# Opening of a two-block hybrid network: modulation columns in four pieces, six projection blocks summed feature by feature

## The chip, the cores and the metric

The kernel runs on one core of a Trainium2 chip. The metric is the device time of one execution in microseconds (us). The core has five engines that run their own instruction streams and meet at semaphores: PE (matrix products), DVE, ACT and POOL (elementwise work), and SP, which here only issues DMA transfers. ACT can issue DMAs too.

## The reference, cut to what matters

The reference runs a first block (a conditioned mLSTM/S5 hybrid mixer with a convolutional GLU) and then a second one (dilated attention, convolution, cross attention, MLP) on 512 tokens of width 1024, in float32. The change touches the head of the first block:

```
mod = silu(c) @ w_ada + b_ada                      # [6*1024], c is one row of 1024
sh1, sc1, g1, sh2, sc2, g2 = split(mod, 6)
h   = standardize(x) * (1 + sc1) + sh1             # x is [512, 1024]
proj = h @ w_in + b_in                             # split into xm, om, ip, fp, us, ga, gb
... us -> S5 recurrence -> gelu -> w_s5_glu        # S5 branch
... xm -> causal conv -> silu -> q, k; xm -> v; chunked mLSTM over 4 heads
```

`sh1` and `sc1` come from the first two sixths of `w_ada`, 8 MB of the 24 MB. All of `h` hangs on them, and nearly all of PE's work hangs on `h`.

## The kernel before, in words

Features lie on the 128 partitions. `h` is held transposed as eight feature tiles of 128 features by 512 tokens (`KD = 8`), each as a high part `h_hi` and a low part `h_lo` in a rounded float format. A weight block is split the same way into `w_hi` (ACT, a copy of `raw`, L1232) and `w_lo` (POOL, `raw - w_hi`, L2455), in two halves of 128x512 each. One product of a 1024x128 weight block is 24 passes: `w_hi` by `h_hi`, `w_hi` by `h_lo`, and `w_lo` by `h_hi`, for eight features (`product`, L631, L632 and L637). Results go to eight PSUM banks of 128x512; `take` hands them out in two rings and makes PE wait until the bank's last content has been taken away.

The order of every engine's work is written out by hand. `ORDER` lists the weight blocks as PE uses them: four of `us`, eight of `xm`, eight of `om`, `gate`, eight of `gb` and so on. SP loads them in that order into three `raw` buffers (a buffer is free when POOL has made the low part of the block that was in it), and at certain blocks it first issues other transfers: at `("xm", 5)` the eight transfers that regroup the written rows of `us` into `U5`, at `("om", 2)` the eight that fill `toep`, at `("gb", 0)` half of those that write the S5 outputs, at `("gb", 1)` the load of `ysT`. ACT makes high parts ahead through `high_ahead(key)`: it goes on to the last block whose place is already free, and waits for each block's load in turn, before it takes the result of the current product.

The opening before: SP loads constants, x, then the eight row blocks of `w_ada`'s first sixth (1024 columns each, two rows of blocks per transfer), then those of the second sixth, then the first weight blocks. DVE sums most row blocks times `c_act` (L1852, L1854), PE adds the others and turns the sums into columns (`first_columns` L769, `other_columns` L775). Only when both sixths are done does DVE write `mod`, ACT and DVE modulate the eight transposed tiles in PSUM (L1267, L1860) and split them (L1271, L1743), and PE starts `feature_pair_high` on `us` 0 and 1 (L690), then the other blocks one by one. `keep_busy(n)` runs n products on zeros that only hold PE's clock up. A `te.matmul` on plain float32 (keep-busy, columns) shows as two PE instructions.

After that ACT takes the `us` results (L1294, and a DMA each, L1296), DVE prepares the S5 operands (`G5` and `T5` by `times_powers`, L1998 to L2008, products of 128x2304 and 128x2048), and PE's S5 pieces are placed between blocks by `s5_after`: `s5_kernel` after block 4 of xm, `s5_turn` after 6, `s5_inputs` after om 0, `s5_outputs` after om 5. DVE's state recurrence lies between inputs and outputs. Then come `gate`, the turned values (`turn_values`, L758), `gb` 0 to 3 and `head_inputs` 0 to 3 (q and k of the four heads, L909 and L910). ACT's `head_inputs(h)` waits for `ys_ls.all`, since q and k are written over the S5 branch's buffers; the banks that PE needs for heads 2 and 3 are free when ACT has taken heads 0 and 1.

```
def head_inputs(h):                        # ACT
    act.wait_ge(*ys_ls.all)
    for n, dst in enumerate((q_all, k_all)):
        act.wait_ge(*qk_mm[h, n])
        sc.activation(dst[:, h, :], ps_of(("qk", h, n))[:, :], ACT.Copy)...

act.wait_ge(*gemm["gate", 0])              # ACT, gate
for signal_ in ys_rows_out:
    act.wait_ge(*signal_.all)
sc.activation(rows8[0:8, :], ps_of(("gate", 0))[0:8, :], ACT.Copy)...
```

Of the kernel before, what the change touches and what calls it, by code (L numbers as in the profile page):

```python
# [12 lines left out]
P = 128  # L13
# [142 lines left out]
def build(nc, io, out):  # L156
    with ExitStack() as ctx:
# [40 lines left out]
        w_lo = place("w_lo", 18432, [NSPL, BW], F32R)  # L198
        cols = place("cols", 21504, [NCOL])
# [48 lines left out]
        ada_place = [(0, 2 * i, part(buf, 2 * (i % 2) * D, 2, D)) for i, buf in enumerate((flat_xc, flat_xc, flat_xm, flat_xm))]  # L248
        ada_place += [(1, 2 * i, part(buf, at, 2, D)) for i, (buf, at) in enumerate(((usys, 0), (usys, 2 * D), (s5a, 8704)))]
        ada_place += [(1, 6 + i, part(s5a, 8704 + (2 + i) * D, 1, D)) for i in range(2)]  # L250
        ada_rows_at = {(p_, k0 + i): (n, place_[:, i, :]) for n, (p_, k0, place_) in enumerate(ada_place) for i in range(place_.shape[1])}

        ADA_PE = ((1, 3), (1,))
        ada_acc = [grow, scr[:, 0:2, :].rearrange("p a b -> p (a b)")]
# [97 lines left out]
        def feature_blocks(stage, w, c0, n):  # L352
            for m in range(n):
                BLOCKS[stage, m] = [w_cols(w, KD, c0 + m * P)]
# [8 lines left out]
        feature_blocks("us", w_in, OFF_US, US)  # L363
        feature_blocks("xm", w_in, OFF_XM, KD)
# [49 lines left out]
        SLOT = {("mix", 0, 4): 9, ("mix", 0, 6): 10, ("mix", 1, 0): 11, ("mix", 1, 2): 12, ("mix", 1, 4): 3, ("mix", 1, 6): 4, ("fd1", 1, FH - 1): 5, ("fd1", 1, 8): 6, ("ud1", 1, UH - 4): 7, ("ud1", 1, UH - 2): 8}  # L414
        BEFORE, AHEAD, held, turn_ = {}, [], {}, 0
        for key in ORDER:
            if key not in SLOT:
                SLOT[key], turn_ = turn_ % NSPL, turn_ + 1
            BEFORE[key] = held.get(SLOT[key])
            held[SLOT[key]] = key  # L420
# [59 lines left out]
        TAGS = ["x", "hd0", "hd1", "hd2", "hd3", "mem", "m0", "m0n", "m1", "m1n", "m2", "m2n", "f0", "f1", "f", "cv", "w", "c", "z0", "z1", "z2"]  # L480
# [11 lines left out]
        ada_in = [signal(f"ada{i}_in", 1, 16) for i in range(len(ada_place))]  # L492
# [16 lines left out]
        hi_set = signal("w_hi_set", HALVES)  # L509
        lo_made = signal("w_lo_set", HALVES)  # L510
# [30 lines left out]
        h1_sv, h2_sv, cn_sv = stages("turned_biased", h1=range(0, KD, 2), h2=range(0, KD, 2), cn=AT)  # L541
        h1_dv, h2_dv = stages("turned_biased_by_dve", h1=range(1, KD, 2), h2=range(1, KD, 2))
# [218 lines left out]
        def first_columns(part_):  # L761

            ps = take("misc", ("ada", part_), mod_set[part_])
            pe.wait_ge(*c_set.all)
            for kk in ADA_PE[part_]:
                n, rows_ = ada_rows_at[part_, kk]
                pe.wait_ge(*ada_in[n].all)
                for f in range(KD):
                    te.matmul(ps[:, f:f + 1], rows_[:, f * P:(f + 1) * P], c_act[:, kk:kk + 1], start=(kk == ADA_PE[part_][0] and f == 0), stop=False)  # L769

        def other_columns(part_):

            pe.wait_ge(*ada_sum[part_])
            for f in range(KD):
# [1870 lines left out]
```

## Time and profile before

| what | value |
|---|---|
| time, three runs | 1602.12, 1602.23 and 1604.11 us, median 1602.23 |
| span of the profiled execution (first to last instruction) | 1604.7 us |
| PE busy | 1574.8 us, 98% of the span |
| DVE, ACT, POOL busy | 47%, 40%, 42% |
| first product on h starts | 41.95 us |
| six blocks (us 0 to 3, xm 0 and 1) done, xm 2 starts | 77.81 us |

The profile holds no time of its own for the execution beside its span. The span is 2.5 us over the median of the runs and 0.6 us over the longest of them, so a difference worked out in the span is added to the median.

A row of a timeline gives the start and the length of a merged run of instructions, the engine, the line, what was written from what, the count, and in brackets the idle time before it with what ended that. A row of windows gives each engine's busy time in a stretch, the granted clock of PE (1.00 is 2.4 GHz, 0.50 is 1.2 GHz), the share of the DMA engines and GB/s.

### The profile page before, as it was taken

What the parts mean: (1) busy time and instruction counts of PE and PEld (TensorE: products, weight loads), DVE (VectorE), ACT (ScalarE), POOL (GpSimd) and SP (SyncE); (2) the same over time, 40 slices, a digit from 0 to 9 for tenths busy, and PEclk for the clock granted to TensorE, in tenths of its full rate; (3) what the DMA queues carried; (4) which work ended last, traced back from release to release, by engine and by line L of the source; (5) the groups of instructions that cost most, each with busy time, mean ns of one, the idle gap of its engine ahead of it and who ended that gap; (6) DMA issues with size and microseconds to landing.
All of it is one profiled execution on the core that took longest, in us unless ns stands there. A gap on an engine that the chain in (4) does not pass through costs nothing.

```text
span 1604.7 us, 19156 instructions
## 1 busy us (share of the span) xinstructions
PE 1574.8 (98%) x7560; PEld 1289.5 (80%) x7560; DVE 753.8 (47%) x1333; ACT 637.3 (40%) x1145; POOL 680.4 (42%) x518
## 2 busy tenths in 40 slices
PE   7999999999997999999999999999999999999998
PEld 5788867788896888888888887778878888888886
DVE  5999424646586352133308799752442421012203
ACT  3543563453434332233322335672452442224322
POOL 1584233244543544444455464004314444444442
PEclk8999999999999999999999999999999999999999
DMA  9576522278533353333333432002212332333332
GB/s 316 131 114 148 132 79 79 65 224 289 196 92 118 107 171 124 98 101 92 97 123 102 137 105 89 5 14 79 80 39 84 102 103 99 99 93 92 105 94 78
DMA packets 221706, 180.31 MB, mean 112 GB/s; under 512 B 24232, under 2 KB 184360, under 8 KB 221488
## 3 DMA queue, kind: packets, MB, share of 16 engines
q1 hardware_dynamic: 214512, 167.00, 35.8%
q10 hardware_dynamic: 7104, 12.08, 2.2%
q8 instruction: 60, 0.98, 0.2%
q14 instruction: 30, 0.25, 0.1%
HBM read 172.49 MB, written 6.55 MB: 112 GB/s over the span
## 4 chain that ended last, share of the span: by engine, by line
PE 76%; DVE 4%; ACT 2%; POOL 0%; issue 0%; DMA 0%; DVEq 0%; ACTq 0%
PE bank L631 13%; PE bank L632 13%; PE bank L637 13%; PE bank L714 9%; PE bank L713 9%; PE bank L718 9%; PE bank L758 2%; PE bank L1105 1%; PE bank L1076 1%; PE bank L741 1%; PE bank L742 1%; PE bank L743 1%; PE bank L1162 1%; PE bank L967 1%; PE bank L1148 0%; PE bank L1149 0%
## 5 line engine op out<-in xcount | busy, mean ns | idle before, releaser
L2455 POOL TENSOR_TENSOR w_lo<-raw,w_hi 128x512 fp32r<-128x512 f32 (+1 forms) x484 | 646.6, 1360 | 871.6 <-ACT w_hi L1232 871.0
L1232 ACT ACTIVATE w_hi<-raw 128x512 fp32r<-128x512 f32 (+1 forms) x484 | 276.2, 620 | 336.5 <-PE bank L718 255.9
L631 PE MATMUL bank<-h_hi,w_hi 128*128 128x512 f32 x936 | 367.2, 392 | 0.0
L632 PE MATMUL bank<-h_lo,w_hi 128*128 128x512 f32 x936 | 364.3, 389 | 0.0
L637 PE MATMUL bank<-h_hi,w_lo 128*128 128x512 f32 x936 | 250.3, 389 | 0.0
L631 PEld LDWEIGHTS bank<-h_hi,w_hi 128*128 128x128 f32 x936 | 175.7, 188 | 39.0 <-issue 2.4
L632 PEld LDWEIGHTS bank<-h_lo,w_hi 128*128 128x128 f32 x936 | 175.7, 188 | 36.6 <-issue 0.7
L637 PEld LDWEIGHTS bank<-h_hi,w_lo 128*128 128x128 f32 x936 | 175.7, 188 | 36.6
L2282 DVE SCALAR_TENSOR_TENSOR bank<-att_area,cols,bank 128x512 f32<-128x512 f32 x116 | 87.6, 755 | 3.9
L713 PE MATMUL bank<-w_hi,u_hi 128*128 128x512 f32 x224 | 87.1, 389 | 0.0
L714 PE MATMUL bank<-w_hi,u_lo 128*128 128x512 f32 x224 | 87.1, 389 | 0.0
L1815 DVE SCALAR_TENSOR_TENSOR x_tok<-bank,sm,x_tok 128x512 f32<-128x512 f32 x16 | 12.0, 749 | 150.3 <-PE bank L718 79.1
L2407 DVE TENSOR_TENSOR rel<-rel 128x512 f32<-128x512 f32 x32 | 23.1, 722 | 100.8 <-ACT rel L1720 100.8
L718 PE MATMUL bank<-w_lo,u_hi 128*128 128x512 f32 x224 | 68.9, 389 | 0.0
L1834 DVE TENSOR_TENSOR bank<-bank,grow 128x512 f32<-128x512 f32 x24 | 16.6, 691 | 99.9 <-PE bank L718 50.2
L713 PE MATMUL bank<-w_hi,h_hi 128*128 128x512 f32 x160 | 63.1, 395 | 0.0
L714 PE MATMUL bank<-w_hi,h_lo 128*128 128x512 f32 x160 | 62.3, 389 | 0.0
L713 PE MATMUL bank<-w_hi,act_hi 128*128 128x512 f32 x136 | 52.9, 389 | 0.0
L714 PE MATMUL bank<-w_hi,act_lo 128*128 128x512 f32 x136 | 52.9, 389 | 0.0
L2228 DVE TENSOR_SCALAR cv_t<-tmp_f,cols 128x512 f32<-128x512 f32 x22 | 12.0, 546 | 80.8 <-ACT tmp_f L1558 80.8
L718 PE MATMUL bank<-w_lo,h_hi 128*128 128x512 f32 x160 | 49.3, 389 | 0.0
L714 PEld LDWEIGHTS bank<-w_hi,u_lo 128*128 128x128 f32 x224 | 42.1, 188 | 8.7
(439 smaller groups left out, 2639.9 us busy)
## 6 DMA issues: line engine op xcount, KB each, us to landing
raw<-in_w_in SPq DMA_DIRECT2D x57, 512.0 KB, 4.2
raw<-in_w_ffn_up SPq DMA_DIRECT2D x44, 512.0 KB, 3.9
raw<-in_w_up SPq DMA_DIRECT2D x32, 512.0 KB, 4.0
raw<-in_w_down SPq DMA_DIRECT2D x32, 512.0 KB, 3.7
ada_ring<-in_w_ada SPq DMA_DIRECT2D x24, 512.0 KB, 5.8
raw<-in_w_ffn_down SPq DMA_DIRECT2D x20, 512.0 KB, 3.7
raw<-in_w_s_glu SPq DMA_DIRECT2D x16, 256.0 KB, 3.1
raw<-in_w_mlstm_down SPq DMA_DIRECT2D x8, 512.0 KB, 6.7
```

The lines of the kernel that those rows point to most:

```text
L631: te.matmul(ps, wv[0][:, i, :], rh, start=(i == 0), stop=False)
L632: te.matmul(ps, wv[0][:, i, :], rl, start=False, stop=False)
L637: last = te.matmul(ps, wv[1][:, i, :], rh, start=False, stop=(i == kt - 1))
L713: te.matmul(bank[b][:, :], ah, wv[0][:, i, :], start=g == g_first and i == 0, stop=False)
L714: te.matmul(bank[b][:, :], al, wv[0][:, i, :], start=False, stop=False)
L718: last = te.matmul(bank[b][:, :], ah, wv[1][:, i, :], start=False, stop=g == g_last and i == gn - 1)
L758: last = te.transpose(ps[0:s_.shape[1], i * P:i * P + s_.shape[0]], s_, ident[0:s_.shape[0], 0:s_.shape[0]])
L1232: sc.activation(W_HI[SLOT[key]][:, part_], raw[:, RAW_SLOT[key], part_], ACT.Copy).then_inc(*hi_set.up((key, n_)))
L1834: ve.tensor_tensor(z, z, grow[:, s_], ALU.mult).then_inc(*dve.step())
L2282: dve.settle().scalar_tensor_tensor(acc, upad[:, f, j:j + S], w_, acc, ALU.mult, ALU.add).then_inc(*dve.step())
L2407: ve.tensor_tensor(sq, rl, rl, ALU.mult).then_inc(*u_sq.up(m))
L2455: gp_.tensor_tensor(W_LO[s_][:, part_], raw[:, RAW_SLOT[key], part_], W_HI[s_][:, part_].bitcast(F32), ALU.subtract).then_inc(*lo_made.up( ...
```

## The change

`w_ada`'s first two sixths are loaded in four chunks of two features each: 256 shift columns beside 256 scale columns, all eight row blocks. PE makes chunk 0's eight columns alone (32 products of one column); for chunks 1 to 3 DVE sums six row blocks and PE adds the other two. After each chunk the weights of two features for six blocks (us 0 to 3, xm 0 and 1) are loaded into the space of the `raw` buffers, split by ACT and POOL into the space of the `w_hi` and `w_lo` buffers, and PE adds each feature's eighteen passes into six banks as that feature of `h` comes. Transposes go through one bank and the columns through another; ACT writes the modulated tile to `scr` in SBUF, and `h_lo` is made from there. The constants are loaded by ACT's queue. xm 2 and xm 3 are split into other buffers, and S5's pieces, the S5 transfers and ACT's and DVE's work on the S5 outputs are placed later.

```diff
+    def chunk_columns(c):                                         # PE
+        pe.wait_ge(*c_set.all)
+        if c > 0:
+            pe.wait_ge(*mod_set[1, c - 1])
+        for kk in range(ADA_SUMMED if c > 0 else 0, KD):              # ADA_SUMMED = 6
+            pe.wait_ge(*ada_in[c][kk // 4].all)
+            for g in range(4):
+                last = te.matmul(bank[7][:, g:g + 1], ada_chunk[c][:, kk, g * P:(g + 1) * P], c_act[:, kk:kk + 1], ...)
+        if c > 0:
+            pe.wait_ge(*ada_sum["chunk", c])
+            for g in range(4):
+                last = te.matmul(bank[7][:, g:g + 1], ada_acc[c][:, g * P:(g + 1) * P], ones[:, 0:1], ...)
+        last.then_inc(*ada_col.up(("chunk", c)))
+    def open_product(f, between):                                 # PE
+        rh, rl = h_hi[:, f, :], h_lo[:, f, :]
+        pe.wait_ge(*h1_lo[f])
+        pe.wait_ge(*hi_set["open", f])
+        for b, (wh, wl) in enumerate(ws):                             # six banks
+            te.matmul(bank[b][:, :], wh, rh, start=(f == 0), stop=False)
+            te.matmul(bank[b][:, :], wh, rl, start=False, stop=False)
+            if f == KD - 1:
+                ...  # the low pass here, gemm.up(OPEN[b])
+            for work in between.get(b, []):
+                work()
+        if f < KD - 1:
+            pe.wait_ge(*lo_made["open", f, 1])
+            ...  # six low passes
 ...
-            keep_busy(8)
+            keep_busy(14)
+            chunk_columns(0)
+            turn_h1(0)
+            keep_busy(3)
+            for f in range(KD):
+                if f == KD - 1:
+                    open_product(f, {})
+                elif f % 2 == 0:
+                    open_product(f, {1: [lambda: turn_h1(f + 1)]})
+                else:
+                    open_product(f, {3: [lambda: chunk_columns((f + 1) // 2), lambda: turn_h1(f + 1)]})
-            s5_after = {4: [s5_kernel], 6: [s5_turn(0), s5_turn(1)], 8: [s5_inputs], 13: [s5_outputs]}
+            s5_after = {7: [s5_kernel], 10: [s5_turn(0), s5_turn(1)], 12: [s5_inputs], 15: [s5_direct]}
             feature(("gate", 0), ...)
+            s5_outputs()
 ...
+            def open_high(f):                                     # ACT
+                act.wait_ge(*open_in[f // 2 % 2][f // 2, 1])
+                sc.activation(open_w[:, :, f * P:(f + 1) * P], open_raw...[f], ACT.Copy)   # 128x768
+            def h1_high(f):
+                act.wait_ge(*turned["h1", f])
+                act.wait_ge(*mod_set[1, f // 2])
+                sc.activation(scr[:, f % 2, :], bank[6][:, :], ACT.Identity, bias=..., scale=...)
+                act.settle().activation(h_hi[:, f, :], scr[:, f % 2, :], ACT.Copy)
+            open_high(0)
             for f in range(KD):
+                h1_high(f)
+                if f < KD - 1:
+                    open_high(f + 1)
+            high_to(1)                                                # xm 2 and xm 3
             ... # Exp (E9), Sin (pw5)
             for m in range(US):
-                high_ahead("us", m)
                 ... # take us m, DMA of its rows
             for n in range(2 * KD):                                   # xm, om
-                    high_ahead("xm", m)
+                    if ("xm", m) not in OPEN:
+                        high_ahead("xm", m)
             high_ahead("gate", 0)
+            s5_outputs()
             act.wait_ge(*gemm["gate", 0])
 ...
-            ys_gelu(0) ... ys_gelu(3) between values_out and high_ahead("gb", 0)
+            conv_out(2, 4)
             gate_branch(0)
+            conv_out(4, 8)
+            forget_gates()
+            high_ahead("gb", 1)
+            for J in range(US):
+                ys_gelu(J)
             gate_branch(1)
-            forget_gates()
             head_inputs(0)
 ...
+            for f in range(KD):                                   # DVE
+                c = f // 2
+                if f % 2 == 0:
+                    chunk_modulation(c)          # two small adds from bank 7 into mod
+                h1_low(f)                        # h_lo = scr - h_hi
+                if c + 1 < NCHUNK:
+                    chunk_sums(c + 1, 4 * (f % 2), 4 if f % 2 == 0 else ADA_SUMMED)   # 128x512 each
+            dve.wait_ge(*gemm[OPEN[-1]])         # before G5; T5 waits for gemm of xm 3
 ...
+            ... # ys_raw and the low parts of ys: now after the gates' "neg"
+            for k in range(KD):                                   # POOL, before all other low parts
+                pool.wait_ge(*hi_set["open", k])
+                ... # lo of feature k: 128x512 and 128x256
 ...
+            for c in range(NCHUNK):                               # SP, after x
+                ... # chunk c, four transfers of 512 KB (chunk 3 waits for chunk 0's columns)
+                if c >= 2:
+                    sp.wait_ge(*lo_made["open", 2 * (c - 2) + 1, 1])
+                ... # features 2c, 2c+1 of the six blocks
+            s5_matrices()
             for r_, (key, parts) in enumerate(STREAM):
+                if r_ < NRAW:
+                    sp.wait_ge(*lo_made["open", KD - 3 if r_ == 0 else KD - 1, 1])
-                if key == ("om", 2):     # toep
+                if key == ("om", 4):
-                if key == ("gb", 0):     # S5 outputs written
+                if key == ("gb", 2):
-                if key == ("gb", 1):     # ysT loaded
+                if key == ("gb", 3):
```

## Rows read from the trace of the kernel before

**Rows 1.** Windows: busy us by engine, granted clock, DMA share, GB/s

```profile
41.95:77.81 35.86, 35.86 (x152) 29.52 (x153) 34.46 (x57) 18.95 (x27) 19.78 (x10) 0.94 0.48 128
77.81:223.32 145.51, 145.51 (x937) 118.34 (x935) 105.61 (x123) 73.41 (x118) 74.14 (x43) 1.00 0.61 126
16.00:22.60 6.60, 6.45 (x30) 6.37 (x31) 5.15 (x5) 3.63 (x4) 0.00 (x0) 0.50 1.03 413
```

**Rows 2.** Timeline of PE, opening: start, us, line, count

```profile
1.55 9.12 PE L795 MATMUL bank<-scr,ones 128*128 128x512 f32 x16 [1.55 <-DVE scr L1904]
...
15.96 3.57 PE L769 MATMUL bank<-sm,xcT 128*128 128x1 f32 x16 [0.57 <-DMA xcT<-in_w_ada]
...
24.65 1.84 PE L775 MATMUL bank<-ones,grow 128*128 128x1 f32 x16
...
28.61 3.60 PE L795 MATMUL bank<-scr,ones 128*128 128x512 f32 x8
...
41.95 0.76 PE L690 MATMUL bank<-h_hi,w_hi 128*128 128x512 f32 x1 [3.16 <-DVE h_lo L1743]
...
77.81 0.39 PE L631 MATMUL bank<-h_hi,w_hi 128*128 128x512 f32 x1
```

**Rows 3.** Timeline of PE behind gate

```profile
184.11 1.91 PE L758 MATMUL bank<-ident,xmT 128*128 128x128 f32 x16
...
216.36 1.02 PE L909 MATMUL bank<-xcT,grow 128*128 128x512 f32 x2
```

**Rows 4.** Timeline of POOL

```profile
35.65 7.42 POOL L2455 TENSOR_TENSOR w_lo<-raw,w_hi 128x512 fp32r<-128x512 f32 x6 [34.71 <-ACT w_hi L1232]
...
69.44 37.41 POOL L2455 TENSOR_TENSOR w_lo<-raw,w_hi 128x512 fp32r<-128x512 f32 x12 [0.56 <-ACT w_hi L1232]
```

**Rows 5.** Timeline of DVE: one operation on two SBUF operands, twice

```profile
267.19 1.41 DVE L2096 SCALAR_TENSOR_TENSOR branch<-branch,scr 128x512 f32<-128x512 f32 x1
...
277.96 0.69 DVE L2096 SCALAR_TENSOR_TENSOR branch<-branch,scr 128x512 f32<-128x512 f32 x1
```

**Rows 6.** Timeline of ACT, opening and xm

```profile
39.16 0.73 ACT L1267 ACTIVATE bank<-bank,mod 128x512 f32<-128x512 f32 x1
...
47.39 1.28 ACT L1288 ACT_TABLE_LOAD   x1
...
51.22 0.45 ACT L1290 ACTIVATE s5a<-s5a 128x288 f32<-128x288 f32 x1 [0.92 <-DVE s5a L1939]
53.51 1.19 ACT L1294 ACTIVATE usys<-bank,cols 128x512 f32<-128x512 f32 x1 [1.84 <-PE bank L696]
...
88.57 1.15 ACT L1232 ACTIVATE w_hi<-raw 128x512 fp32r<-128x512 f32 x2 [4.43 <-DMA raw<-in_w_in]
```

**Rows 7.** DMA issues: count, KB each, us from issue to landing

```profile
raw<-in_w_in SPq DMA_DIRECT2D x57, 512.0 KB, 4.2
...
us_rows<-usys ACTq DMA_DIRECT2D x4, 256.0 KB, 2.1
```

**Rows 8.** Timeline of SP's and ACT's DMA issues

```profile
76.03 4.89 SPq L2524 DMA_DIRECT2D usys<-us_rows  x8
...
168.87 4.63 ACTq L1334 DMA_DIRECT2D ys_rows<-s5a  x4
...
177.34 0.38 SPq L2546 DMA_DIRECT2D usys<-ys_rows  x1
```

**Rows 9.** Timeline of ACT and DVE behind gate

```profile
187.42 0.57 ACT L1366 ACTIVATE rows<-bank 8x512 f32<-8x512 f32 x1
...
189.31 2.07 ACT L1374 ACTIVATE v_tok<-bank 128x512 f32<-128x512 f32 x4 [1.32 <-issue]
...
192.69 1.11 ACT L1378 ACTIVATE usys<-usys 128x512 f32<-128x512 f32 x1
...
204.66 0.63 ACT L1387 ACTIVATE rows<-rows 4x512 f32<-4x512 f32 x1
...
216.29 0.41 DVE L2087 TENSOR_SCALAR rows<-rows 4x512 f32<-4x512 f32 x1
```

More of the change, by code:

```diff
@@ L246, in build @@
         T5 = [part(flat_xc, 2048 * i, NST, LC, S5G) for i in range(2)]
[L248 to L254, printed above, removed]
+        OPEN = [("us", m) for m in range(US)] + [("xm", 0), ("xm", 1)]
+        NOPEN, NCHUNK, CHUNK = len(OPEN), KD // 2, 2 * P
+        ada_chunk = [part((flat_xm, flat_xc, usys)[c % 3], 0, KD, 2 * CHUNK) for c in range(NCHUNK)]
+        ada_acc = {c: grow[:, 512 * (1 - c % 2):512 * (2 - c % 2)] for c in range(1, NCHUNK)}
+        ADA_SUMMED = 6
+        open_lo = [place("open_lo_a", X + 23040, [4, BW], F32R), place("open_lo_b", X + 14080, [2, BW], F32R)]
+        open_raw = [part(raw[:, :, :].rearrange("p a b -> p (a b)"), 2 * NOPEN * P * i, 2, NOPEN * P) for i in range(2)]
         ys_hi = place("ys_hi", X + 12288, [US, S], F32R)
@@ new lines, in chunk_columns, with turn_h1 @@
+            if c > 0:
+                pe.wait_ge(*ada_sum["chunk", c])
+                for g in range(4):
+                    last = te.matmul(bank[7][:, g:g + 1], ada_acc[c][:, g * P:(g + 1) * P], ones[:, 0:1], start=False, stop=(g == 3))
+            last.then_inc(*ada_col.up(("chunk", c)))
+        def turn_h1(f):
+            pe.wait_ge(*xn_set["x1"])
+            pe.wait_ge(*scale_set["x3"])
+            if f > 0:
+                pe.wait_ge(*h1_lo[f - 1])
+            for t in range(TT):
+                last = te.transpose(bank[6][:, t * P:(t + 1) * P], xn1[:, t, f * P:(f + 1) * P], ident[:, :])
+            last.then_inc(*turned.up(("h1", f)))
@@ L825, in tensor @@
                 transpose(("c5", i), [c_nat[i][:, J, :, :].rearrange("p a b -> p (a b)") for J in range(4)], c_turned[2 * i + 1])
-            for m in range(2, US):
-                feature(("us", m), h_hi, h_lo, h1_ready, us_out[m])
             def s5_kernel():
@@ L2066, in vector @@
                 conv(f)
-            dve.wait_ge(*ys_in.all)
-            for J in range(US):
-                ve.scalar_tensor_tensor(ysT[:, J, :], usT[:, J, :], col("s5_d", J), ysT[:, J, :], ALU.mult, ALU.add).then_inc(*ys_raw.up(J))
             lo, hi = slice(0, H1), slice(32, 32 + H1)
@@ L2087, in vector @@
             dve.settle().tensor_scalar(R(5, lo), R(5, lo), -1.0, None, ALU.mult).then_inc(*gates_dve.up("neg"))
+            dve.wait_ge(*ys_in.all)
+            for J in range(US):
+                ve.scalar_tensor_tensor(ysT[:, J, :], usT[:, J, :], col("s5_d", J), ysT[:, J, :], ALU.mult, ALU.add).then_inc(*ys_raw.up(J))
+            for J in range(US):
+                low_part(ys_hs, J, ys_lo[:, J, :], usT[:, J, :], 1.0, ys_hi[:, J, :], ys_ls)
             def glu(m):
```

215 lines of the change are left out of this document (109 added, 106 removed).

## The prediction

> **What bounds the kernel now.** I read the windows first, the whole span and then the opening. From 77.81 to 223.32 us PE is busy for 145.51 of 145.51 us at the full granted clock [rows 1]: behind the opening nothing ends last but PE's own passes. So a stretch is worth what PE stands idle or slow in it, and every new wait of PE there is paid in full. PE's timeline then shows where it idles: products on h start at 41.95, after a wait of 3.16 us for h_lo, and the six blocks end with xm 2's start at 77.81 [rows 2]. The 35.86 us between have a mean clock of 0.94 [rows 1]; as the only levels are 1.00 and 0.50, 2.15 us were lost to the lower one. Last I read what PE's next banks and weights wait for behind the opening: ACT, POOL and the DMA issues [rows 4 to 9]. Those chains are hidden now; the reader is to see how long each is, because the change moves PE nearer to them.
>
> **The new opening.** Unit prices first. The six blocks are 144 passes of 512 columns. Of 35.86 us I take off 2.15 for the clock and 0.95 for eight transposes (sixteen take 1.91 [rows 3]); 32.8 us remain, 0.228 a pass, 5.47 a block. A one-column product is two instructions, sixteen of them 1.84 us, 0.115 each, and 3.57 us for the same sixteen where the granted clock was 0.50 [rows 1, 2]. Keep-busy passes at the full clock take 3.60/8 = 0.45 [rows 2].
>
> PE's start: sixteen keep-busy instructions end at 10.67 [rows 2], twelve more take 5.4, so 16.1. By then chunk 0 should be there: at 15.96 the kernel before had x and two MB of w_ada [rows 2], the same bytes. Chunk 0's columns are 64 instructions, 7.4 us: 23.4. A transposed tile (0.48) and six keep-busy instructions (2.7) follow: 26.6. Beside them runs the chain modulation, ACT, DVE to h_lo, which took 2.8 us from ACT's 39.16 [rows 6] to PE's 41.95 [rows 2], so it is covered. The loop adds 32.8 us of passes, 7 x 0.48 for tiles, and 72 column instructions for chunks 1 to 3, 8.3: 44.5, and ends at 71.1 if nothing waits.
>
> What waits is DVE. Between two h_lo of an even feature and the next it makes four sums; an operation of that size on two SBUF operands takes 0.69 us, and 1.41 where POOL is in an operation [rows 5]. POOL makes 1.24 (128x512) and about half of that per feature [rows 4]. In turns that is 5 x 0.69 + 1.9 = 5.3 us against PE's 18 x 0.228 + 0.48 = 4.6: 0.7 late, and 1.9 where POOL's next operation also slips in ahead of h_lo. It happens at features 0, 2 and 4. I take the middle, 1.3 x 3 = 3.9 (bounds 0 and 5.7). Odd features hold chunk columns, 2.8 us more of PE, and cover DVE. So the end is at 75.0; the eight transposes that lay ahead of 77.81 come behind it, 0.95. xm 2 could start at 75.95: **1.9 us gained** (5.8 without DVE's delay).
>
> The open point is the clock. It fell in the kernel before while PE ran one-column products and waited (0.50 from 16.0 to 22.6 [rows 1]), by 5.3 us after the keep-busy's end at 10.67; from 24.65 to 28.61 columns and a tile ran at the full clock's price [rows 2]. The new stretch is 7.4 us of columns without a gap. I take the full clock, since no row shows a fall without an idle gap; the other end is a fall near 20.9, with 22 columns, the tile and most of keep_busy(3) at twice the price: 4.8 us more.
>
> **Behind the opening.** Times here are from its end E. xm 2 takes bank 0, which waits for ACT to take us 0. ACT first splits xm 2 and xm 3 (`high_to(1)`), then does Exp and Sin. xm 3's load waits for POOL's low part of feature 7, which ACT and POOL can make during feature 6's product, about 6.4 before E; 4.2 to land [rows 7], 1.15 to split (two halves [rows 6]), 3.4 for Exp and Sin (47.39 to 51.67 less a wait of 0.92 [rows 6]), 1.19 for us 0 [rows 6]: E + 3.5. PE wants the bank at E + 0.95. **Wait 2.5** (0 if the load is not last, 4 if it lands later). Queued behind it on PE is everything.
>
> xm 5 is next. From us 0's taking PE has xm 2 to 4, 16.4 us. ACT takes us 1 to 3 in about 1.6 us each (1.19 and a DMA issue), 4.8; the last rows land 2.4 later [rows 7]; only then does SP issue the eight U5 transfers, and xm 5's load stands behind them: from the first of those issues at 76.03 [rows 8] to ACT's split at 88.57 it took 12.5 us [rows 6]; half a split 0.6. Sum 20.3, **wait 3.9** (2 to 6). ACT cannot help out: `high_ahead("xm", 2)` makes xm 4 to 6 in one go and stands in that wait.
>
> Then POOL. In the kernel before DVE's large S5 products slowed POOL from 1.24 to 3.12 us a half, 6.2 a block [rows 4], against PE's 5.47, but POOL had started ahead. Now DVE's S5 work starts about when the loop ends, xm 5 to 7 meet it with POOL at zero lead, and POOL's fill of `toep` (behind xm 7) comes before om 0. Following the halves: about 1.4 + 0.7 + 0.7 on xm 5 to 7 and 1.7 on om 0, **4.5** (0 to 6.5).
>
> **Behind gate.** Let G be the end of `s5_outputs`. ACT takes the last outputs at G + 1.05; their rows land 8.5 later (168.87 to 177.34 [rows 8]); only then ACT takes gate, and 1.9 later v_tok [rows 9], the first at 0.52: G + 12.0. PE has 1.91 for eight and eight transposes [rows 3] and gb 0, 5.47: G + 7.4. 4.6, and 0.3 because the later tiles then follow ACT's pace: **4.9** (4 to 6). Before, om 6, om 7 and gate lay between and hid this.
>
> Next, `ys_gelu` waits for `ys_raw`, which DVE now makes behind the gates' chain. From G + 12.0 ACT has 3.6 of values, 1.15 of split, six conv outputs (3.5), gb 0 (0.7): 21.0. Forget gates to the negated maximum took 204.66 to 216.70, 12.05 [rows 9]: 33.0. ys_raw 0.75, four gelus with a copy of 0.6 each (1.11 [rows 9]) 6.9, gb 1 0.7, first copy of q 0.6: 42.0. PE wants head 2's bank at: V2 and V3 done at G + 14.0, plus the 23.05 us that lay from there to 216.36 (216.36 - 184.11 - 9.2 [rows 3]) = 37.05. That is 4.9; without POOL beside it DVE's chain is some 2 us shorter, so **4.5** (2 to 7). Head 3 then waits for gb 2, the floors' table load and two copies: **1.5** (0 to 2.5).
>
> **Clock.** Three of these waits (xm 5, values, head 2) leave PE idle over 3 us. The idle of 3.16 at 41.95 came with 2.15 us lost [rows 1, 2]. I charge one of three: **2.1** (0 to 6.5).
>
> **At nothing:** constants on ACT's queue (ACT waits for them anyway; x comes earlier, which DVE's sums cover), the opening's weight loads and SP's waits for POOL (each chunk lands an iteration ahead of its use), S5 pieces three to four blocks later (DVE's S5 chain is later by about as much; were it later still, PE would pay one for one), toep's transfers at om 4. Their bounds are 0 to 3 us together.
>
> **Sum:** -1.9 + 2.5 + 3.9 + 4.5 + 4.9 + 4.5 + 1.5 + 2.1 = +22.0 us, in the profiled execution (span 1604.7). I add it to the median of the runs, 1602.23: **1624.2**.
>
> A rule weighed. Rows 4 and 5 show DVE and POOL holding each other up. The Trainium skill (SBUF — State Buffer, Who interferes with whom) says that a DVE instruction with two SBUF inputs and a GpSimd one that reads SBUF exclude each other for a whole instruction, and that one with a single SBUF input does not contend. By that rule moving h_lo's source from PSUM to scr makes h_lo itself a victim, and the sum stays at +22; without it 3.9 and 4.5 fall out and 13.6 remain.
>
> **Rivals.**
> 1. The clock falls in chunk 0's columns: +4.8, 1629. For it: 0.50 after columns [rows 1]. Against: an idle gap came before.
> 2. DVE and POOL hardly meet (ACT's split may come while DVE rests): -3.9 and -4.5, 1615.8. For it: the order of the two within a feature is my estimate. Against: 3.12 us halves [rows 4].
> 3. Faster: nothing in the loop waits and the chains behind it are shorter than I have them, because ACT, SP and the queues have less beside them. Its place is the loop, its price -5.8; it decides as soon as all waits behind come to less than that: 1596.4 at best. For it: in the rows of before PE has no wait at all there. Against: two of the waits, U5 and the values, are DMA chains with measured lengths.
> 4. Gain and waits cancel, 1602: it needs the same loop and only the values' wait.
>
> **Chances.** Forecast 0.45 (own range 1612 to 1636), rival 1 0.25, rival 2 0.13, rival 4 0.07, rival 3 0.10. What a measurement can tell from no change is 0.2%, 3.2 us. Faster 0.10, same 0.08, slower 0.82. The range 1600 to 1640 leaves out rival 3 and the tails of rival 1, under 2 in 10.
>
> **What would show it.** Six blocks done near 75 and their passes at a granted clock of 1.00 from 26 on; PE idle about 2.5 us ahead of xm 2 with us 0's ACT row as releaser, 4 us ahead of xm 5's first pass with w_hi as releaser and behind it a DMA of raw; POOL rows of 3 us beside xm 5 to 7; PE idle near 5 us ahead of the second eight turned values and ahead of head 2. It is wrong if PE is busy without a break from the opening to head 3, or if the loop takes 60 us instead of 48.

## The result, and the profile after

The changed kernel takes 1639.64 us (median of 4 runs, 1638.62 to 1642.09); the kernel before, on the same chip, 1603.17. The ratio is 1.0223, 95% interval 1.0209 to 1.0236: slower. Forecast were 1624.2 us, 1612 to 1636 for that case, and a range of 1600 to 1640: the median lies 0.36 us inside the range, and two of the four times (1640.55 and 1642.09) lie above it. In the profiled executions the span went from 1604.7 to 1638.7 us, 34.0 more, where the prediction summed 22.0. The times differ by 36.5. In every run with both numbers the time is some 1.8 us above the span, so the profiled execution of the kernel before was some 3.3 us longer than its median, that of the changed kernel 0.9. At the first decay rows, behind q and k of the heads (L961, before L932), the changed kernel is 35.6 us late (259.24 against 223.69), at the end 34.0: the difference arises in the first 260 us.

Windows of the changed kernel, from the start of chunk 0's columns on; the columns are the stretch, its length, busy time of PE, PE's weight loads, DVE, ACT and POOL (with counts), PE's granted clock, DMA share and GB/s:

```profile
16.00:30.31 14.31, 14.31 (x72) 12.28 (x72) 4.52 (x14) 4.25 (x6) 3.42 (x3) 0.64 1.10 353
30.31:79.38 49.07, 49.07 (x246) 41.55 (x245) 27.97 (x35) 19.36 (x27) 22.33 (x18) 0.90 0.49 129
79.38:126.11 46.73, 39.27 (x154) 30.61 (x152) 45.43 (x51) 17.69 (x28) 27.76 (x10) 0.89 0.60 102
126.11:161.00 34.89, 27.98 (x182) 23.51 (x182) 16.60 (x17) 15.25 (x23) 16.62 (x11) 0.85 0.80 154
161.00:220.00 59.00, 55.92 (x493) 48.68 (x491) 42.59 (x83) 16.87 (x27) 15.31 (x13) 1.00 0.33 85
220.00:260.00 40.00, 36.68 (x126) 24.21 (x126) 14.01 (x18) 33.14 (x52) 13.53 (x11) 0.91 0.40 110
```

Read two columns together. Busy PE against the length gives the idle time: none in the opening, 7.5, 6.9, 3.1 and 3.3 us in the four stretches behind it, where the kernel before had 145.51 busy of 145.51 [rows 1]. The clock gives what passes lost: length times (1 - clock) is 5.2, 4.9, 5.1, 5.2, 0 and 3.6 us; before it was 2.15 in the loop [rows 1]. (Ahead of h the kernel before lost another 3.3 us between 16.00 and 22.60 [rows 1].) In the opening PE is never idle, and still loses 10 us.

What PE waited for, up to 320 us (engine, line, what released it: us in total, times, longest):

```profile
PE bank L761 <- ACT s5a L1373: 6.9, 1, 6.9
PE bank L761 <- ACT v_tok L1430: 4.5, 1, 4.5
PE bank L634 <- ACT w_hi L1265: 4.0, 1, 4.0
PE bank L634 <- ACT usys L1348: 2.9, 1, 2.9
PE bank L938 <- ACT usys L1476: 1.6, 2, 1.0
...
PE bank L640 <- POOL w_lo L2524: 0.5, 2, 0.3
PE bank L961 <- ACT usys L1476: 0.3, 1, 0.3
```

Three of these were forecast with their releaser and nearly their size (xm 2 2.9, xm 5 4.0, values 4.5). POOL's and those at heads 2 and 3 (L938) were forecast too, and came smaller; L961 is the bank of the first decay rows. The longest, at the turned S5 values (L761 by L1373), was not. PE's timeline shows them, and what stands behind each:

```profile
15.66 10.35 PE L771 MATMUL bank<-sm,xmT 128*128 128x1 f32 x64
...
26.77 4.11 PE L826 MATMUL bank<-scr,ones 128*128 128x512 f32 x6
...
79.38 1.04 PE L761 MATMUL bank<-ident,s5a 128*128 128x128 f32 x8
83.33 0.50 PE L634 MATMUL bank<-h_hi,tail_m 128*128 128x512 f32 x1 [2.91 <-ACT usys L1348]
86.24 1.69 PE L640 MATMUL bank<-h_hi,tail_m 128*128 128x512 f32 x4
89.61 1.07 PE L640 MATMUL bank<-h_hi,tail_m 128*128 128x512 f32 x4
...
105.58 0.76 PE L634 MATMUL bank<-h_hi,w_hi 128*128 128x512 f32 x1 [4.02 <-ACT w_hi L1265]
109.13 1.91 PE L640 MATMUL bank<-h_hi,w_lo 128*128 128x512 f32 x4
...
144.83 1.91 PE L761 MATMUL bank<-ident,xcT 128*128 128x128 f32 x16
153.65 3.65 PE L761 MATMUL bank<-ident,xcT 128*128 128x128 f32 x16 [6.91 <-ACT s5a L1373]
...
221.44 3.68 PE L761 MATMUL bank<-ident,xmT 128*128 128x128 f32 x16 [4.52 <-ACT v_tok L1430]
```

Chunk 0's 64 column instructions take 10.35 us instead of 7.4: the clock falls near 19. Each long wait is paid twice: four passes take 1.69 or 1.91 us behind it and 1.07 further on, sixteen transposes 3.65 instead of 1.91.

The surprise is read one engine further, in ACT's timeline and in that of SP's DMA issues:

```profile
75.27 1.15 ACT L1265 ACTIVATE tail_m<-raw 128x512 fp32r<-128x512 f32 x2 [0.49 <-DMA raw<-in_w_in]
...
81.81 0.44 ACT L1345 ACTIVATE s5a<-s5a 128x288 f32<-128x288 f32 x1 [2.45 <-DVE s5a L2007]
...
139.32 1.15 ACT L1265 ACTIVATE w_hi<-raw 128x512 fp32r<-128x512 f32 x2 [4.49 <-DMA raw<-in_w_in]
...
150.71 1.15 ACT L1265 ACTIVATE w_hi<-raw 128x512 fp32r<-128x512 f32 x2 [9.66 <-DMA raw<-in_w_in]
...
152.91 2.56 ACT L1373 ACTIVATE s5a<-bank 128x512 f32<-128x512 f32 x5 [0.48 <-ACT scr L1410]
```

```profile
90.17 5.50 SPq L2602 DMA_DIRECT2D usys<-us_rows  x8
95.71 36.20 SPq L2627 DMA_DIRECT2D raw<-in_w_in  x7
134.68 10.14 SPq L2609 DMA_DIRECT2D s5a<-k_rows  x8
144.87 9.43 SPq L2627 DMA_DIRECT2D raw<-in_w_in  x4
```

toep's eight transfers (134.68) now stand ahead of om 4's load. ACT has come to `high_ahead("om", 2)`, which wants that load, and stands 9.66 us in the wait, with the copies of the turned values queued behind it. PE wants those banks. The first two lines belong to xm 2: ACT has split xm 3 by 76.42, then does Exp and Sin (L1345) ahead of us 0, and Sin waits 2.45 us for DVE.

### The profile page after: what moved, and what is told of

It is laid out like the page before. It is cut to its first block, busy times and chain, and to the rows that moved or that the text cites. A ratio compares the mean times of both kernels' runs of the same rounds, so it can differ in the third digit from the quotient of the medians.

```text
span 1638.7 us, 19322 instructions
## 1 busy us (share of the span) xinstructions
PE 1598.0 (98%) x7622; PEld 1306.1 (80%) x7622; DVE 745.0 (45%) x1348; ACT 640.3 (39%) x1146; POOL 678.4 (41%) x522
## 4 chain that ended last, share of the span: by engine, by line
PE 75%; DVE 4%; ACT 2%; POOL 0%; issue 0%; DMA 0%; DVEq 0%; ACTq 0%
PE bank L634 12%; PE bank L635 12%; PE bank L640 12%; PE bank L717 9%; PE bank L716 9%; PE bank L721 9%; PE bank L761 2%; PE bank L1134 1%; PE bank L1105 1%; PE bank L744 1%; PE bank L746 1%; PE bank L745 1%; PE bank L1191 1%; PE bank L996 1%; PE bank L1178 0%; PE bank L1177 0%
## 5 line engine op out<-in xcount | busy, mean ns | idle before, releaser
L2524 POOL TENSOR_TENSOR w_lo<-raw,w_hi 128x512 fp32r<-128x512 f32 (+1 forms) x468 | 618.7, 1346 | 827.0 <-ACT w_hi L1265 826.4
L1265 ACT ACTIVATE w_hi<-raw 128x512 fp32r<-128x512 f32 (+1 forms) x468 | 266.9, 619 | 329.7 <-PE bank L721 255.9
L634 PE MATMUL bank<-h_hi,w_hi 128*128 128x512 f32 x888 | 351.1, 395 | 4.0 <-ACT w_hi L1265 4.0
L635 PE MATMUL bank<-h_lo,w_hi 128*128 128x512 f32 x888 | 347.9, 392 | 0.0
L640 PE MATMUL bank<-h_hi,w_lo 128*128 128x512 f32 x888 | 238.8, 391 | 0.5 <-POOL w_lo L2524 0.5
L634 PEld LDWEIGHTS bank<-h_hi,w_hi 128*128 128x128 f32 x888 | 168.5, 190 | 41.7 <-issue 6.8
L635 PEld LDWEIGHTS bank<-h_lo,w_hi 128*128 128x128 f32 x888 | 168.3, 190 | 35.3 <-issue 0.7
L640 PEld LDWEIGHTS bank<-h_hi,w_lo 128*128 128x128 f32 x888 | 166.9, 188 | 36.8 <-POOL w_lo L2524 2.0
L716 PEld LDWEIGHTS bank<-w_hi,u_hi 128*128 128x128 f32 x224 | 42.1, 188 | 8.8
L721 PEld LDWEIGHTS bank<-w_lo,u_hi 128*128 128x128 f32 x224 | 42.0, 188 | 8.7
```

The lines of the kernel that those rows point to most:

```text
L634: te.matmul(ps, wv[0][:, i, :], rh, start=(i == 0), stop=False)
L635: te.matmul(ps, wv[0][:, i, :], rl, start=False, stop=False)
L640: last = te.matmul(ps, wv[1][:, i, :], rh, start=False, stop=(i == kt - 1))
L716: te.matmul(bank[b][:, :], ah, wv[0][:, i, :], start=g == g_first and i == 0, stop=False)
L721: last = te.matmul(bank[b][:, :], ah, wv[1][:, i, :], start=False, stop=g == g_last and i == gn - 1)
L1265: sc.activation(W_HI[SLOT[key]][:, part_], raw[:, RAW_SLOT[key], part_], ACT.Copy).then_inc(*hi_set.up((key, n_)))
```

## Experiments

The times below are medians, to be held against the changed kernel's 1639.64 us.

**e1: us taken first.**

```diff
             high_to(1)
-            (Exp, Sin)
             for m in range(US): (take us m, DMA of its rows)
+            (Exp, Sin)
```

> ACT takes us 0 to 3 and issues their row DMAs before Exp and Sin; nothing else differs from the changed kernel. Theory (the wait ahead of xm 2 is ACT's own order of work): the idle of 2.91 us at 83.33 goes, and with it the half-clock stretch of 84 to 88 us (1.7 us lost). us 3 is taken 5.6 us earlier, so U5's transfers and the xm 5 load behind them land 5.6 us earlier too, near 99.8, and PE, which comes 4.6 us earlier, waits 2.9 there instead of 4.0. Sum -5.7 us, some 1634. Rival A (DVE and POOL): POOL's low parts of xm 5 to 7, now met with less cover, take some of it back; POOL waits of 2 us or more would show: 1636. Rival B (xm 5's load is bound by something other than U5's place): its wait grows to about 8 us and takes everything back: 1640.

1640.47, ratio 1.0226 (1.0211 to 1.0241). Nothing gained, as rival B had it, but by another way. The waits of PE:

```profile
PE bank L761 <- ACT s5a L1373: 10.1, 1, 10.1
PE bank L761 <- ACT v_tok L1430: 4.5, 1, 4.5
PE bank L634 <- ACT w_hi L1265: 2.7, 1, 2.7
PE bank L640 <- POOL w_lo L2524: 2.7, 8, 0.5
```

The wait at xm 2 is gone and xm 5's is 2.7, both as the theory had it; block k5 (`s5_kernel`, PE's L862) starts at 120.20 instead of 126.11. POOL takes 2.2 of the gain. The rest ends at toep: its transfers are issued at 134.56, where they were at 134.68, and the wait behind them is 10.1 instead of 6.9.

**e2: toep's transfers at om 6.**

```diff
-                if key == ("om", 4):
+                if key == ("om", 6):
```

> SP issues the eight transfers that fill toep at om 6 instead of om 4. Theory (om 4's load stands behind toep's transfers, ACT stands in its wait for that load, and so the banks of the turned S5 values are not taken): the idle of 6.91 us at 153.65 goes, and the half-clock loss of 2.8 us behind it: -9.7 less up to 1.5 for the copies that still pace the second sixteen transposes, some 1631. Rival A: the same wait comes back two blocks later, at om 6 or at the direct S5 products that read toep: ACT idle near 10 us behind a raw load, PE idle 3 to 7 us at 165 to 195, 1637 to 1640. Rival B: the turned values wait for DVE's T5, not for ACT's order: no change in the wait, 1640.

1631.79, ratio 1.0177 (1.0161 to 1.0193): 7.9 less. The wait falls from 6.9 to 0.2 and did not come back at om 6. That om 4's load stood behind toep is shown. POOL waits rose from 0.5 to 3.1 in this run, in which xm 5's load came 2.9 us sooner.

**e3: S5 outputs ahead of gate.**

```diff
-            feature(("gate", 0), ...)
             s5_outputs()
+            feature(("gate", 0), ...)
```

> PE makes the S5 outputs ahead of gate's product instead of behind it. Theory (the values wait for the S5 rows' DMA round trip, which gate's 5.5 us of passes can cover): the idle of 4.52 us at 221.44 falls to under 0.5 and the half-clock loss of 3.0 us behind it goes; DVE's last states (ready at 196.9 in the changed kernel) come 0.2 us after PE: -7.3, some 1632. Rival A: PE now waits for DVE's states for some us ahead of the outputs, and the values' wait is only moved: 1637 to 1640. Rival B: ACT, which takes gate's result only behind the rows, sets the heads' time, and the waits at heads 2 and 3 (1.9 us) grow by what the values' wait loses: 1637.

1634.2, ratio 1.0195 (1.0177 to 1.0213): 5.4 less. The values' wait is gone, with its half-clock stretch; the waits at heads 2 and 3 grew from 1.6 to 3.7. Theory and rival B each hold in part: the DMA round trip was the wait, and 2 us of it had covered the heads.

**e4: passes and columns mixed.**

```diff
-            chunk_columns(0)
+            chunk_columns(0, lambda: keep_busy(1))    # after rows 1, 3 and 5
...
-                    open_product(f, {3: [chunk_columns, turn_h1]})
+                    open_product(f, {0: [columns of row 6], 1: [of row 7], 2: [of the sums], 3: [turn_h1]})
```

> One keep-busy product (two passes of 512 columns, 0.9 us) after each second row of chunk 0's columns, three in all; the columns of chunks 1 to 3 in three lots of eight instructions between the first blocks' passes of the odd features instead of in one stretch. Theory (the clock falls behind a stretch of one-column products with or without an idle gap): granted clock 1.00 from 16 to 30 us, -5.1 + 2.7 = -2.4; the three half-clock stretches at 40, 54 and 67 us go, -5.1; the six blocks end near 71.9 and the time is some 1632. Rival A (the half clock had hidden DVE's four sums): waits for h_lo of about 1.3 us at features 2, 4 and 6 come in its place: 1636. Rival B (the clock falls for another reason): the same losses, and 2.7 us of passes on top: 1642.

1647.58, ratio 1.0274 (1.0259 to 1.0289): 8 us worse. Windows of this kernel:

```profile
15.85:18.50 2.65, 2.65 (x20) 2.17 (x19) 2.17 (x10) 2.11 (x4) 0.00 (x0) 1.00 1.09 352
18.50:20.00 1.50, 1.50 (x14) 1.50 (x13) 0.59 (x1) 0.00 (x0) 1.49 (x1) 0.88 1.10 347
20.00:36.00 16.00, 16.00 (x49) 11.45 (x50) 2.64 (x5) 2.14 (x3) 2.57 (x4) 0.50 0.75 242
56.00:64.00 8.00, 8.00 (x30) 6.65 (x31) 2.99 (x6) 2.14 (x3) 1.80 (x2) 0.57 0.57 100
```

Two 512-column passes among sixteen column instructions don't hold the clock; they stretch the half-clock time to 16 us. In the loop the lots of eight lost nothing at two features of three and 3.4 us at the third. No wait for h_lo came up, so rival A fell. Rival B comes nearest, with larger losses than it had; what lets the clock fall, e7 tells.

**e7: the same sums as 512-column products**.

```diff
-                for g in range(4):
-                    te.matmul(bank[7][:, g:g + 1], ada_chunk[c][:, kk, g * P:(g + 1) * P], c_act[:, kk:kk + 1], ...)
+                te.matmul(bank[7][:, :], ones[:, :], ada_chunk[c][:, kk, :], ...)
```

> The changed kernel, but each four one-column products of the chunks (eight instructions, 0.92 us) are one product of 512 columns (two instructions, 0.9 us) with ones as the weights; it leaves out the weighting by silu(c) and the turning into columns, so only the time counts. Theory (the kind of product lets the clock fall, not the wait or the amount of time): granted clock 1.00 from 16 us to the end of the six blocks, which end near 69.3 instead of 79.4; all behind moves along: 1630. Rival A (the clock falls in this stretch whatever PE does there, as by the load of memory traffic): 0.50 again from 20 to 30 us: 1640. Rival B (DVE's sums, which the half clock hid, hold up h_lo): waits for h_lo of 3.9 us in the loop: 1634.

1632.11, ratio 1.0175 (1.0159 to 1.0191). Windows, and PE's timeline:

```profile
16.00:30.31 14.31, 14.31 (x47) 7.94 (x46) 7.43 (x17) 6.38 (x9) 5.05 (x5) 1.00 1.10 353
26.29:71.09 44.80, 44.80 (x191) 32.83 (x191) 30.14 (x39) 17.95 (x26) 23.06 (x18) 1.00 0.63 173
```

```profile
16.57 7.03 PE L770 MATMUL bank<-xmT,ones 128*128 128x512 f32 x16
...
71.10 1.04 PE L761 MATMUL bank<-ident,s5a 128*128 128x128 f32 x8
```

Same data, same memory traffic (353 GB/s), no idle time in either, and the clock stays at 1.00: the kind of product was the cause, and rival A fell. The edit changes the columns of an instruction and the number of weight loads beside it together (46 for 72 in this window); which of the two counts is not shown. The six blocks end at 71.1, 8.3 us sooner than at 79.38; 7.5 of that reach the end. The theory had 69.3: 1.1 of the 1.8 missing was lost ahead of the loop, most of it because keep-busy ended at 16.73 here and at 15.82 in the changed kernel. No wait for h_lo, so rival B fell too, though with little to spare. DVE, from one h_lo to the next:

```profile
37.56 0.69 DVE L1798 SCALAR_TENSOR_TENSOR h_lo<-scr,h_hi 128x512 fp32r<-128x512 f32 x1 [1.69 <-ACT h_hi L1332]
...
42.20 0.68 DVE L1798 SCALAR_TENSOR_TENSOR h_lo<-scr,h_hi 128x512 fp32r<-128x512 f32 x1
```

**e5: the three mended waits together** (e1, e2 and e3).

> The three edits to waits together: us 0 to 3 taken ahead of Exp and Sin, toep's transfers at om 6, S5 outputs ahead of gate. Theory (alone, the first edit's 5.9 us were given back at toep, which the second now keeps out of the way): the gains add, -5.7 + 2 (POOL) - 7.8 - 5.4 = -17 against the changed kernel, some 1623. Rival (POOL, slowed by DVE's S5 products, paces xm 5 to om 3 whatever comes before): POOL waits of 6 us or more, and the first edit is worth nothing here either: 1627.

1626.08, ratio 1.014 (1.0118 to 1.0162): 13.6 less, where e2 and e3 alone gave 7.9 and 5.4. So the first edit adds nothing that these runs can tell. That is the rival's time, but not its mechanism in full: POOL waits come to 3.6 in nine waits, not to 6, and xm 5 waits 3.2, where it waited 1.1 in e2.

**e6: U5's transfers at xm 7, the fill of toep behind xm 4** (on e5).

```diff
-                if key == ("xm", 5):     # U5
+                if key == ("xm", 7):
...
-            pool_low_to(INDEX["xm", 7])
+            pool_low_to(INDEX["xm", 4])
             gp_.memset(toep, 0.0)...
```

> As the kernel with three waits mended, and U5's transfers issued at xm 7 instead of xm 5, and POOL's fill of toep between xm 4 and xm 5 instead of behind xm 7. Theory (xm 5's load stands behind U5): the wait at xm 5 (2.7 in the kernel with us taken first) and the 1.7 lost to half clock behind it go, -4.4; POOL then meets DVE without the cover that this wait gave it, 3.2 us a half against PE's 2.7, and POOL waits grow from 2.7 to some 4: -3 in all, 1620. Rival A: POOL takes all of it back (waits of 7 us): 1623. Rival B: U5's transfers delay xm 7 instead, by 4 us or more: 1623.

1627.31, ratio 1.0143 (1.0122 to 1.0163): no gain in time, though xm 5's wait is gone and POOL's is 4.2, as forecast. PE's timeline shows where it went, first this kernel, then e5:

```profile
173.03 3.68 PE L893 MATMUL bank<-usys,s5a 128*128 128x64 f32 x32
177.27 5.60 PE L893 MATMUL bank<-usys,s5a 128*128 128x64 f32 x32 [0.56 <-DVE s5a L2117]
182.80 13.92 PE L904 MATMUL bank<-s5a 64*128 64x63 f32 x128
```

```profile
177.67 7.25 PE L893 MATMUL bank<-usys,s5a 128*128 128x64 f32 x64
184.85 7.36 PE L904 MATMUL bank<-s5a 64*128 64x63 f32 x128
```

PE reaches the direct S5 products (L893) 4.6 us earlier, waits 0.56 us for DVE in the midst of these 64-column passes, and runs at 0.50 from just behind the gap to 199 us: 10.2 us for a gap of 0.56. This execution (1629.47 us, mean clock 0.984) is the slowest of the four; the fastest took 1623.77 at 0.990. Over the span these means differ by some 10 us of clock, so the fall seems not to have come, or not whole, every time.

**e8: T5's products left out** (on e1).

> The kernel with us taken first, but DVE fills T5 with zeros instead of making it by its six products of 128x2048; that part of the computation is left out. Theory (POOL, at 3.2 us a half beside DVE's products, paces the raw buffers and so the issue of toep's transfers, which is why the 5.9 us gained ahead of block k5 were given back): POOL halves at 1.25 us from about 108 us on, POOL waits below 1 us instead of 2.7, toep issued near 127 instead of 134.6, the wait at the turned S5 values 3 us or less instead of 10.1: 1630. Rival (toep's issue is set by the written rows of K or by the order of loads): toep issued at 132 or later, a wait of 8 us or more: 1638.

1635.66, ratio 1.0198 (1.0177 to 1.0218): 4.8 less than e1. Behind toep's fill eight POOL halves take 12.45 us instead of 19.03, toep is issued 8.6 us behind k5's start (131.10) instead of 14.4, and the wait is 6.1 instead of 10.1. Neither side's signs came in full. POOL's pace did carry part of e1's gain away, 4.0 of the 10.1 us of wait; xm 5's load came later here (wait 5.4), which blurs the rest.

**e9: fill behind xm 6, S5 inputs after om 3** (on e6).

```diff
-            s5_after = {..., 12: [s5_inputs], ...}
+            s5_after = {..., 11: [s5_inputs], ...}
...
-            pool_low_to(INDEX["xm", 4])
+            pool_low_to(INDEX["xm", 6])
```

> As the kernel with U5 and the fill moved, but POOL's fill of toep stands behind xm 6's low parts (its profile shows POOL idle for 2.4 us ahead of the fill while xm 5 was ready), and PE makes the S5 inputs after om 3 instead of om 4. Theory 1 (an idle gap of 0.56 us among the 64-column passes of the direct S5 products let the clock fall from 178 to 200 us, 10.2 lost; DVE one block earlier takes the gap away): granted clock 1.00 there, -10.8. Theory 2 (POOL, given a lead ahead of DVE's products, keeps it): POOL waits of 4.2 us go. Sum: some 1612. Rival A (the clock falls in 14 us of 64-column passes with or without a gap): 1623. Rival B (POOL waits come back with the same sum further on): 1616.

1620.42, ratio 1.0107 (1.009 to 1.0124): 6.9 less than e6. The same 64-column passes take 7.25 and 7.36 us without a gap, so theory 1 holds and rival A falls. POOL waits are gone. But 4.8 us came back at once, as rival B has it with another engine: PE's row, then DVE's.

```profile
118.38 3.66 PE L862 MATMUL bank<-s5a,grow 128*32 128x128 f32 x64 [4.77 <-DVE s5a L2076]
```

```profile
100.11 2.50 DVE L2066 TENSOR_TENSOR s5a<-s5a 128x2304 f32<-128x2304 f32 x1
...
114.82 3.50 DVE L2076 SCALAR_TENSOR_TENSOR s5a<-s5a 128x2304 f32<-128x2304 f32 x1
```

Block k5 now waits for G5, whose six products on DVE (100.11 to 118.32) start 10 us later than in the changed kernel: 5.2 by e1's edit, which put Exp and Sin behind us, and the rest by this one, as DVE's smaller products ahead of G5 now meet a busy POOL (L2048 1.5 us for 0.41 in e6).

**e10: ys_raw ahead of the gates' chain** (on e9; DVE's four products stand again ahead of the gates' chain, as in the kernel before).

> As the kernel before it, with DVE's four products for ys_raw ahead of the forget gates' chain instead of behind it (the place that the change moved them from). Theory: ACT's gelus wait for them no more (5.4 us), the banks of head 2 and head 3 come free some 5 us earlier, and the waits of 2.8 + 0.3 us there go: -3, some 1609. Rival (the gates' chain, 2.7 us later, is what PE then waits for, ahead of the decay rows): 1612.

1617.05, ratio 1.008 (1.0066 to 1.0093): 3.4 less. The waits at heads 2 and 3, 3.7 us in e9, are gone, the wait ahead of the decay rows, where the rival saw it grow, stays at 0.3.

**e11: rows, turned** (on e10).

```diff
+    te.matmul(bank[7][:, :], c_act[:, kk:kk + 1].broadcast_to([P, P]), ada_chunk[c][:, kk, :], ...)   # PE
+    sc.activation(row, bank[7][0:1, :], ACT.Copy)                                                     # ACT
+    te.matmul(bank[7][:, g:g + 1], row[:, g * P:(g + 1) * P], ones[0:1, 0:1], ...)                    # PE, 4 times
```

> As the kernel before it, with the chunk sums made as rows: silu(c) is the weights (128 equal columns), w_ada the moving 512 columns; ACT copies one row to SBUF, and PE turns it into four columns by eight one-column instructions. Theory (the stretches of one-column products let the clock fall in the opening): granted clock 1.00 up to the end of the six blocks, -10.2, plus 1.4 for the longer way from the last row to h and up to 1.5 for later chunks: -7.5, some 1601. Rival A (eight one-column instructions are enough to let it fall): 1609. Rival B (the copy and the turning make the loop wait for h_lo by 1 us at features 2, 4 and 6): 1604.

1616.21 (1611.92 to 1624.64), ratio 1.0077 (1.0056 to 1.0099): not told apart from e10 by these runs. The clock is 1.00 up to 111 us and the six blocks end 5.2 us sooner (74.89 against 80.07). At k5, which waits 7.2 for G5, 4.0 of that is left. Both rivals fell; what took the gain is DVE again.

**e12: ten keep-busy products instead of fourteen** (on e11).

> As the kernel before it, with ten keep-busy products ahead of chunk 0 instead of fourteen: they end near 13.1 instead of 16.7. Theory (chunk 0 has landed by then; x is standardized by 19): -3.6, some 1597.5. Rival A (chunk 0 lands later, PE waits for it and the clock falls in the gap): 1600 to 1605. Rival B (x, standardized at 19.0, is late for the first turned tile): -2, 1599.

1610.92, ratio 1.0046 (1.0032 to 1.006). PE waits 0.6 us for chunk 0 and starts on it at 12.46; the loop starts 3.0 us sooner, and nothing is lost to the clock before 110 us, so rival A has the wait but not the fall. The median is 5.3 under e11's, more than the 3.0; e11's own times spread over 12.7 us. This is the fastest of the kernels with the new opening, 28.7 us under the changed one and 0.46% over the kernel before. What is left ahead of the heads is one wait:

```profile
PE bank L871 <- DVE s5a L2092: 4.7, 1, 4.7
...
PE bank L641 <- POOL w_lo L2540: 0.9, 2, 0.5
PE bank L772 <- DMA xmT<-in_w_ada: 0.6, 1, 0.6
```

k5 one block later was not tried.

## Why the prediction was right, and where it was not

The sign and the kind were right: PE had no slack behind the opening [rows 1], the opening gained too little, and chains that had been hidden came to light. Step by step, in the profiled execution:

| step of the prediction | forecast | measured |
|---|---|---|
| opening, until xm 2 could start | -1.9 | +2.6 (80.42 against 77.81) |
| us 0 in bank 0 | 2.5 | 2.9 |
| xm 5 behind U5 | 3.9 | 4.0 |
| POOL's low parts | 4.5 | 0.5 |
| S5 pieces, toep at om 4 ("at nothing") | 0 | 6.9 |
| values | 4.9 | 4.5 |
| heads 2 and 3 (0.3 of it at the decay rows) | 6.0 | 1.9 |
| clock behind the opening | 2.1 | 10.4 |
| sum | 22.0 | 33.7 (span: 34.0) |

The 10.4 are summed over windows of 1 us, on busy time alone; the rest of the 13.9 us in the windows above fell on idle time. At the first decay rows the changed kernel is 35.6 us late, so some 1.9 us have no term here.

- **The opening.** "I take the full clock" was the step that failed: rival 1 came true, 5.2 us from 16 to 30.31 for its 4.8. What no case held is that chunks 1 to 3 would each lose 1.7 as well. Without the clock and without DVE's delay the prediction had the six blocks end at 71.1; e7, with the clock kept, ends them at 71.1. So the prices and the arrivals were near, but the tenth is luck: 79.38 less the 10.2 lost to the clock is 69.2 in the changed kernel, whose chunk 0 began at 15.66 and not at 16.1. DVE's 3.9 never came. In e7 DVE took 4.64 us from one h_lo to the next, not 5.3: the first of the four sums, with one large operand, took 0.48, the other three 3.60, and POOL's next operation did not slip in. PE took 4.7 for the same stretch, so h_lo came just in time, and no wait shows in e4 or e7.
- **xm 2, xm 5, values.** Three waits right in place and nearly in size; e1, e6 and e3 take each away by moving what it hung on. The values hold by the forecast's own terms (the rows landed 8.2 us later, for 8.5). The sizes of the other two are luck in part. At xm 2 ACT was done with xm 3's split 3.0 us ahead of the blocks' end, where my sum has 1.05; but Sin waited 2.45 us for DVE, a kind of wait that I had taken off the row's time. At xm 5 the U5 transfers and the load behind them took 14.6 us, for 12.5 before [rows 6, 8] and 11.7 to 15.6 over the runs; PE needed 18.2 us for xm 2 to 4 where I had 16.4, since 1.7 went to the clock.
- **POOL.** The mechanism holds: its halves took 3.2 us beside DVE's large products, as in [rows 4]:

```profile
105.51 19.41 POOL L2524 TENSOR_TENSOR w_lo<-raw,w_hi 128x512 fp32r<-128x512 f32 x6 [8.15 <-ACT w_hi L1265]
```

  The size did not, because I added two waits that cover each other in part: while PE waits for xm 5, POOL catches up. In e2, e3 and the changed kernel, which do the same up to there, waits of 1.1, 2.4 and 4.0 at xm 5 go with 3.1, 1.1 and 0.5 at POOL. The two together came to 4.5 us here, 5.4 in e1, 4.2 in e2 and e6, 3.5 in e3, 6.8 in e5, 6.5 in e8; I had 8.4. A half takes 1.56 where T5's products are left out (e8). The Trainium skill (SBUF — State Buffer, Who interferes with whom) has the two exclude each other where DVE reads two inputs from SBUF and POOL reads SBUF too. The trace agrees: POOL's half took 3.2 us beside these products and 1.27 without (140.03), DVE's product of 128x2304 3.6 us beside POOL (92.57) and 2.5 without (99.69). The prediction leaves out a condition where it says that one SBUF input does not contend (the page says so outside DVE's two-port modes), and the trace has a counterexample: DVE's tensor_scalar of 128x512 at L2095, with one input, took 1.40 to 1.51 us beside POOL and 0.41 without (138.26). h_lo, the victim that the prediction named, took 0.69 us all eight times: POOL's operations began behind it.
- **Cost at nothing.** Here the prediction missed a wait of its own kind. It asked who is late for the S5 pieces, not what is queued behind toep's transfers on SP (om 4's load) and behind that load on ACT. The rule was applied at U5, and not 45 us later to the same pattern.
- **Heads.** The cause was right: e10 puts ys_raw back ahead of the gates' chain, and the waits at L938 go. The wait was 1.6 + 0.3 in part because PE itself came some 3 us late, held up by the half clock behind the values; in e3, without that, the two waits at L938 are 3.7. Why these too are some 2 us under the forecast was not followed.
- **Clock.** One fall in three waits was charged; in the changed kernel it fell behind all four waits of 2.9 us or more. So the miss of 11.7 us is 8.3 of clock in the opening (net), 8.3 behind it and 6.9 at toep, less 4.0 (POOL), 3.9 (DVE's delay) and 4.1 (heads) that did not come. Against 1624.2 the median is off by 15.4; the other 3.7 are 0.3 outside the table, 2.5 by which the times differ more than the spans, and 0.9 by which the kernel before came out slower than at first. That the time still lies in the range, by 0.36 us, is partly luck: misses of 23.5 us one way and 12.0 the other.

Where the opening's gain went is shown up to k5. With the clock kept and the waits mended, PE reaches k5 before DVE has G5. In e12 xm 2 could start at 72.91 (71.88 and 1.03), 4.9 us sooner than before, and at the first decay rows PE is 4.8 late (228.5 against 223.7). Of these 9.7 the wait at k5 is 4.7 and the half clock on the work behind it 2.7. Whether the new opening can beat the old one with S5 moved once more is open.

## What to carry to other kernels

When PE has no slack, a wait removed is a gain only up to the next engine in the chain: in e1 POOL and ACT, in e6 a short wait for DVE with the half clock behind it, and in e9 DVE's G5 took back all or much of what the last edit had freed. When a DMA moves in a queue, follow what stands behind it on the queue, and behind the load on the engine that splits it. Two waits of which one gives the other engine time to catch up are not simply added (here 8.4 by adding, 3.5 to 6.8 measured); and check the clock behind each.

## What the runs showed of the hardware that was not expected

- PE's granted clock falls to 0.50 with PE busy all the time, in 64 one-column instructions (changed kernel) and in chunks of 24 behind a loop of 512-column passes. The same data in 16 instructions of 512 columns keep it at 1.00 (e7 without the weighting by silu(c), e11 with it); whether the columns or the weight loads decide is not shown. Mixing two such passes with every sixteen column instructions made the loss larger (8.5 us instead of 5.1, e4).
- In 64-column passes a gap of 0.56 us went with a loss of 10.2 us in the profiled execution (e6); none was lost without the gap (e5, e9). Other executions of e6 were up to 5.7 us shorter, so it seems not to come, or not whole, every time.
- Eight one-column instructions between 512-column passes cost no clock, four times over (e11); three lots of eight per chunk did once in three (e4).
- In three kernels that do the same up to there (e2, e3, changed), ACT's split of the load behind U5's transfers came 11.7, 12.9 and 14.6 us after the first of their issues, and the later it came the less PE waited for POOL behind it (3.1, 1.1 and 0.5 us). A single profile of this stage tells no difference under some 3 us.
